# A new order of work in latent attention, its transfers, and five later borders of a two-block transformer kernel

## The diff under test

Latent attention: the units of the first pair run in the order 0, 1, 4, 2, 3, 5, 6 under a new numbering (units 2 and 3 are the keys now, 4 the rotated queries), and in all pairs the keys come before the rotated queries. The four pieces of the output projection that stand in the attention steps move from steps 11 to 14 to steps 10, 11, 13 and 14; one split moves forward. GpSimd writes only the heads (16 rows of 384) to DRAM at first and repeats them into the 3 MB later, once the first chunk of the first feed-forward layer is done; it loads the norm vectors once half of the attention steps are done. The additions of a bias that GpSimd made in the feed-forward layers and in windowed attention are VectorE's now. Double norm: the split comes ahead of a root and its inverse. The transposes of the gates stand after the first features of the first mLSTM head. Whole-head transposes of differential attention stand after the scores. Last border: one half of the low halves is made in two parts. Last chunk: the second chunks of the two halves of the last product are split over 1024 columns, which is what they hold, and products of the first half stand after the last split.

```diff
+    heads = nc.dram_tensor("heads", (16, 3 * P), F32, kind="Internal").ap()
+    def units_in_order(i):
+        return (0, 1, 4, 2, 3, 5, 6) if i == 0 else range(PAIR_UNITS)
+    def unit_number(i, u):
+        return PAIR_UNITS * i + tuple(units_in_order(i)).index(u)
...
+        if isinstance(c, int) and c in (CHUNKS - 3, CHUNKS - 1):
+            return 1024
...
 (tensor, latent attention)
-                keys = u in (3, 4)
+                keys = u in (2, 3)
...
-        for u in range(2, PAIR_UNITS):
+        for u in (4, 2, 3, 5, 6):
             pair_unit(0, u)
...
-            if 10 < j < 15:
-                output_part(j - 11)
+            if j in PART_STEPS:
+                output_part(PART_STEPS.index(j))
...
 (tensor, mLSTM)
+            if first:
+                gates_by_token()
...
 (tensor, differential attention)
-            if j >= 6 and j % T == 2:
-                diff_by_feature((j - 6) // T)
             diff_weights(j)
             if j + 2 < DIFF_STEPS:
                 diff_scores(j + 2)
+            if j >= 6 and j % T == 2:
+                diff_by_feature((j - 6) // T)
...
 (scalar, double norm)
+        split(BASE["if"][0])
         then_root("pre", 1)
-        split(BASE["if"][0])
...
 (vector, latent attention)
         pair_max(1)
-        pair_unit(1, 2)
+        pair_unit(1, 3)
         pair_normal(0)
...
-            if j in (1, 5):
+            if j in (1, 5, 9):
                 split(c0 + 4 + j // 2)
...
-            if j in (2, 6, 9, 10):
-                split(c0 + (5 + (j // T) * 2 if j < 9 else j - 1))
+            if j in (2, 6, 10):
+                split(c0 + (5, 7, 9)[j // T])
...
 (vector, double norm)
             if t == 1:
+                split(c)
                 if n == 3:
                     root_inverse("pre", 1)
-                split(c)
...
 (vector, feed-forward and windowed attention)
+                    if first:
+                        plus_bias(j, Y, s_(before + "_y"))
...
+        for t in range(2):
+            plus_bias(t, X, s_("ln1_x"))
...
 (vector, last border)
-                lo_half("post", 0, range(4), NG2, ALU.mult)
+                lo_half("post", 0, (0, 1), NG2, ALU.mult)
+                root_inverse("post", 2)
...
+                lo_half("post", 0, (2, 3), NG2, ALU.mult)
                 root_inverse("post", 3)
...
 (vector, last chunk)
-                    elif n == 2 and h == 0:
-                        if t == 3:
-                            split(c + 3)
-                        else:
-                            first_half(t - 1)
-                    elif n == 2:
-                        if t == 0:
-                            first_half(2)
-                            first_half(3)
+                    elif n == 2 and h == 0 and t < 3:
+                        continue
+                    elif n == 2 and h == 0 and t == 3:
+                        split(c + 3)
+                        first_half(0)
+                        first_half(1)
+                    elif n == 2 and h:
+                        if t < 2:
+                            first_half(t + 2)
                         add_normed(t)
...
 (gpsimd)
-        load_gb(a["ln_mix_g"][0], a["ln_mix_b"][0])
         pool.wait_ge(consts_done, 1)
-        pool.dma_start(scr, HEADS_T.unsqueeze(1).broadcast_to([16, P, 3 * P])).then_inc(s_("toeplitz_out"), 16)
+        pool.dma_start(heads, HEADS_T).then_inc(s_("heads_out"), 16)
+        pool.wait_ge(s_("pair_hi"), 8)
+        load_gb(a["ln_mix_g"][0], a["ln_mix_b"][0])
+        pool.wait_ge(s_("heads_out"), 16)
+        pool.wait_ge(chunk_done, BASE["mlp0"][0] + 1)
+        pool.dma_start(scr, heads.unsqueeze(1).broadcast_to([16, P, 3 * P])).then_inc(s_("toeplitz_out"), 16)
```

More of the change, by code:

```diff
@@ L238, in slot @@
         return c % 2
+    def units_in_order(i):
+        return (0, 1, 4, 2, 3, 5, 6) if i == 0 else range(PAIR_UNITS)
+    def unit_number(i, u):
+        return PAIR_UNITS * i + tuple(units_in_order(i)).index(u)
     def wait_unit(e, i, u):
-        if u in (4, 6):
-            e.wait_ge(chunk_done, BASE["pair"][0] + 2 * i + (1 if u == 4 else 2))
+        at = unit_number(i, u) - PAIR_UNITS * i
+        if at in (4, 6):
+            e.wait_ge(chunk_done, BASE["pair"][0] + 2 * i + (1 if at == 4 else 2))
         else:
-            e.wait_ge(s_("pair_f"), 5 * i + min(u, 4) + 1)
+            e.wait_ge(s_("pair_f"), 5 * i + min(at, 4) + 1)
     def unit_bank(n):
@@ L308, in weights_use @@
     def weights_use(j):
-        return BASE["diff"][3] + j + max(0, (j - 2) // T)
+        return BASE["diff"][3] + j + max(0, (j - 3) // T)
     def by_feature_use(h):
-        return BASE["diff"][3] + (DIFF_STEPS + HEADS - 1 if h == HEADS - 1 else 5 * h + 6)
+        return BASE["diff"][3] + (DIFF_STEPS + HEADS - 1 if h == HEADS - 1 else 5 * h + 7)
     def wait_tok(e, t, g, c):
@@ L339, in build @@
     M_T, M_KR = cut(9112, 2, S), cut(8600, S)
-    PAIRS, PAIR_STEPS, PAIR_UNITS, PAIR_AHEAD = 4, 16, 7, 11
+    PAIRS, PAIR_STEPS, PAIR_UNITS, PAIR_AHEAD, PART_STEPS = 4, 16, 7, 11, (10, 11, 13, 14)
     C_N = cut(6040, T, QR + KVR)
@@ L743, in pair_unit @@
             c = c0 + 2 * i + (1 if u >= 5 else 0)
-            sl, n = slot(c), PAIR_UNITS * i + u
+            sl, n = slot(c), unit_number(i, u)
             bank = B[unit_bank(n)]
@@ L763, in pair_unit @@
             else:
-                keys = u in (3, 4)
+                keys = u in (2, 3)
                 nk, x0 = (2, 3) if keys else (3, 0)
-                at = P * (u - 3) if keys else P * u
+                at = P * (u - 2) if keys else P * min(u, 2)
                 wh, wl = (grid(w[sl], 2, 256, 1152) if keys else grid(w[sl], 3, 384) for w in (WH, WL))
@@ L772, in pair_unit @@
                     r = mm3(bank[:], wh[:, k, at:at + P], wl[:, k, at:at + P], YH[:, x0 + k, :], YL[:, x0 + k, :], k == 0, k == nk - 1)
-            r.then_inc(chunk_done if u in (4, 6) else s_("pair_f"), 1)
+            r.then_inc(chunk_done if n - PAIR_UNITS * i in (4, 6) else s_("pair_f"), 1)
         def pair_scores(j):
@@ L779, in pair_scores @@
             if q == 0:
-                for u in (3, 4):
-                    pe.wait_ge(*unit_taken(PAIR_UNITS * i + u))
+                for x in (3, 4):
+                    pe.wait_ge(*unit_taken(PAIR_UNITS * i + x))
                 pe.wait_ge(s_("qr_ready"), i + 1)
@@ L983, in _, with gates_by_token @@
         features(BASE["ml"][0], slot(BASE["ml"][0]), XH, XL, BASE["ml"][2] // 2)
[L984 to L990, removed]
+        def gates_by_token():
+            u0 = BASE["if"][3]
+            for m, src in enumerate((G_U, G_EM)):
+                b = (u0 + m) % 2
+                pe.wait_ge(c_free[b], (u0 + m) // 2)
+                pe.wait_ge(s_("if_g"), 1)
+                for t in range(T):
+                    r = nc.tensor.transpose(C[b][:, tok(t)], src[:, tok(t)], ident[:])
+                r.then_inc(s_("if_t"), 1)
         def head_transposed(name, i, src):
@@ L1034, in after_head, with mlstm_head @@
             head_transposed(name, i, L_H)
-        def mlstm_head(i, ahead):
+        def mlstm_head(i, ahead, first=False):
             c = c0 + 4 * i
             features(c + 1, slot(c0 + 1), XH, XL, rb // 2 + 3 * i + 1)
+            if first:
+                gates_by_token()
             for j in range(2):
@@ L1054, in mlstm_head @@
             after_head("ml", "mix0", i, ahead)
-        with pe.Fori(0, 3) as i:
+        mlstm_head(0, True, True)
+        with pe.Fori(1, 3) as i:
             mlstm_head(i, True)
@@ L1334, in pair_unit @@
             wait_unit(act, i, u)
-            n = PAIR_UNITS * i + u
+            n = unit_number(i, u)
             bank = B[unit_bank(n)]
@@ L1367, in _ @@
         latents_hi((3, 4))
-        pair_unit(0, 3)
+        pair_unit(0, 2)
         pair_unit(0, 5)
@@ L1374, in _ @@
         pair_exp(1)
-        pair_unit(1, 3)
+        pair_unit(1, 2)
         for j in range(PAIR_STEPS):
@@ L1380, in _ @@
                 split(c0 + 4 + j // 2, more=16 * 2 + 192 + 64 * (j // T))
+            elif j == 9:
+                split(c0 + 8)
             if j + 2 < PAIR_STEPS:
                 pair_exp(j + 2)
-            for u in us:
-                if u in (0, 5) and us[0] == u:
+            for u in us[:1]:
+                if u in (0, 2, 5):
                     pair_unit(i, u)
             pair_hi(j)
-            for u in us[1:]:
-                if u in (0, 3, 5):
-                    pair_unit(i, u)
-            if j in (2, 6, 9, 10):
-                split(c0 + (5 + (j // T) * 2 if j < 9 else j - 1))
+            if j in (2, 6, 10):
+                split(c0 + (5, 7, 9)[j // T])
         def splits(c0, n):
@@ L1737, in _ @@
         for j in range(DIFF_STEPS):
+            diff_weights(j)
             if j >= 6 and j % T == 2:
                 diff_hi((j - 6) // T)
-            diff_weights(j)
             if j + 2 < DIFF_STEPS:
@@ L1941, in pair_unit @@
```

(37 more changed lines are left out.)

## The program it belongs to

```python
def _mla(x, w_in, g_q, g_kv, w_uq, w_uk, w_uv, w_o, pos):
    h = x @ w_in
    c_q = _rmsnorm(h[..., :384], g_q)
    c_kv = _rmsnorm(h[..., 384:640], g_kv)
    k_r = _rope(h[..., 640:], pos)
    q = jnp.einsum('bsr,rhd->bshd', c_q, w_uq)
    ...   # causal softmax attention of 8 heads, keys and values from c_kv
    return o @ w_o

def first_block(x, ...):
    for l in range(2):
        y = _mla(x, ...) if l == 0 else _swa(x, ...)   # _swa adds rel_bias[bucket(dist)]
        x = _layernorm(alpha * x + y, ln_mix_g[l], ln_mix_b[l])
        x = _layernorm(alpha * x + jnp.square(relu(x @ w_up[l])) @ w_down[l], ln_mlp_g[l], ln_mlp_b[l])

def second_block(x, ...):
    h = rmsnorm(x, g[0])
    ...   # mlstm (with input and forget gates), diff_attention, retention; gated sum y
    x = x + rmsnorm(y @ w_out, g[1])
    a, u = split(rmsnorm(x, g[2]) @ w_ffn_in)
    x = x + rmsnorm((silu(a) * u) @ w_ffn_out, g[3])
```

## Where the time went without the edit

| what | before |
|---|---|
| time, median of 3 runs (lowest to highest) | 2512.05 us (2510.0 to 2512.78) |
| time of the profiled execution | 2508.56 us |
| its span | 2506.8 us |
| TensorE (PE) busy | 2432.2 us, 97% |
| VectorE (DVE) busy | 1127.8 us, 45% |
| ScalarE (ACT) busy | 886.5 us, 35% |
| PE busy in 0 to 100, 100 to 200 us of the span | 77.45, 92.24 us |
| PE busy in 700 to 800, 1100 to 1200 us | 91.47, 92.67 us |
| PE busy in 1800 to 1900, 1900 to 2000, 2400 to 2500 us | 96.13, 96.25, 96.54 us |
| toeplitz<-Y on GpSimd's queue (3072 KB), issue to landing | 34.4 us |
| GB<-in_ln_mix_g and GB<-in_ln_mix_b (512 KB each) | 4.2 and 5.3 us |

### One profiled run, no edit

The page is one execution under the profiler, slowest core; times in us unless marked ns, Lnnn a source line. Parts: engine busy times, 40 slices in busy tenths (PEclk is TensorE's granted clock), DMA queues, the critical chain, the costliest instruction groups (busy, mean ns, idle before and its releaser), DMA issues.

```text
span 2506.8 us, 29388 instructions
## 1 busy us (share of the span) xinstructions
PE 2432.2 (97%) x11724; PEld 2012.2 (80%) x11724; DVE 1127.8 (45%) x1524; ACT 886.5 (35%) x1449; POOL 108.6 (4%) x157
## 2 busy tenths in 40 slices
PE   8799999999989999998999999999999999999998
PEld 7578888888878888887888888888877788888886
DVE  4456533346656444347554322232346524433334
ACT  4233332233534232225344323332245524522223
POOL 3000200002000100000000000010000000000000
PEclk9899999999989999999999999999999999999999
DMA  5421433223202322332222232222321122332231
GB/s 160 79 68 51 135 101 100 96 90 109 78 18 84 118 95 90 101 101 68 69 82 75 94 101 84 84 76 92 90 66 51 56 96 79 106 101 85 99 101 67
DMA packets 177014, 218.99 MB, mean 87 GB/s; under 512 B 9971, under 2 KB 131008, under 8 KB 176784
## 3 DMA queue, kind: packets, MB, share of 16 engines
q1 hardware_dynamic: 173152, 204.82, 25.5%
q0 software_dynamic: 3760, 12.73, 2.3%
HBM read 212.28 MB, written 5.24 MB: 87 GB/s over the span
## 4 chain that ended last, share of the span: by engine, by line
PE 90%; DVE 5%; ACT 2%; DMA 1%; issue 1%; SPq 0%; DVEq 0%; ACTq 0%
PE A L521 46%; PE B L521 41%; DVE WL L1853 1%; DMA RAW<-in_mla_w_uv 1%; PE C L521 1%; ACT WH L1268 1%; DVE Y L2043 1%; PE C L943 0%; PE C L1158 0%; PE C L801 0%; DVE ar L1921 0%; DMA X<-in_x 0%; DVE st L2024 0%; PE C L999 0%; DVE XL L1868 0%
## 5 line engine op out<-in xcount | busy, mean ns | idle before, releaser
L1853 DVE TENSOR_TENSOR WL<-RAW,WH 128x2048 fp32r<-128x2048 f32 (+2 forms) x197 | 446.1, 2265 | 663.2 <-ACT WH L1268 663.2
L1268 ACT ACTIVATE WH<-RAW 128x2048 fp32r<-128x2048 f32 (+2 forms) x197 | 368.7, 1872 | 619.5 <-PE A L521 554.4
L521 PE MATMUL B<-XH,WH 128*128 128x512 f32 (+1 forms) x1432 | 543.0, 383 | 2.3 <-DVE WL L1853 1.0
L521 PE MATMUL B<-XH,WL 128*128 128x512 f32 (+1 forms) x1432 | 535.0, 378 | 0.0
L521 PE MATMUL B<-XL,WH 128*128 128x512 f32 (+1 forms) x1432 | 521.0, 380 | 4.3 <-DVE XL L1868 4.2
L521 PE MATMUL A<-WH,YH 128*128 128x512 f32 x944 | 368.0, 390 | 3.9 <-DVE WL L1853 2.3
L521 PE MATMUL A<-WH,YL 128*128 128x512 f32 x944 | 367.4, 389 | 0.0
L521 PE MATMUL A<-WL,YH 128*128 128x512 f32 x944 | 367.4, 389 | 0.0
L521 PEld LDWEIGHTS B<-XH,WH 128*128 128x128 f32 x1432 | 269.2, 188 | 70.5 <-issue 14.1
L521 PEld LDWEIGHTS B<-XH,WL 128*128 128x128 f32 x1432 | 269.3, 188 | 50.5
L521 PEld LDWEIGHTS B<-XL,WH 128*128 128x128 f32 x1432 | 261.1, 190 | 53.6 <-DVE XL L1868 5.8
(11 more groups left out here) (303 smaller groups left out, 2152.1 us busy)
## 6 DMA issues: line engine op xcount, KB each, us to landing
RAW<-in_w_in SPq DMA_DIRECT2D x33, 1024.0 KB, 5.1
RAW<-in_mlp_w_up SPq DMA_DIRECT2D x32, 1024.0 KB, 5.4
RAW<-in_mlp_w_down SPq DMA_DIRECT2D x32, 1024.0 KB, 5.0
RAW<-in_w_in SPq DMA_DIRECT2D x48, 512.0 KB, 4.5
RAW<-in_w_ffn_in SPq DMA_DIRECT2D x22, 1024.0 KB, 5.1
RAW<-in_w_ffn_out SPq DMA_DIRECT2D x10, 1024.0 KB, 5.0
RAW<-in_mla_w_o SPq DMA_DIRECT2D x4, 1024.0 KB, 5.1
RAW<-in_swa_w_q SPq DMA_DIRECT2D x4, 1024.0 KB, 5.3
```

The lines of the kernel that those rows point to most:

```text
L521: return nc.tensor.matmul(dst, l, r, start=first, stop=last)
L1268: nc.scalar.activation(WH[s][:, 0:n], RAW[s][:, 0:n], ACT.Copy).then_inc(hi_ready, 1)
L1853: tt(WL[s][:, 0:n], RAW[s][:, 0:n], f32(WH[s][:, 0:n]), ALU.subtract).then_inc(lo_ready, 1)
```

## Expected

The prediction took the kernel as bound by TensorE, busy 97% of the span. Its terms summed to 31 us of gain, less 4 for waits that turn into new ones, giving 2485 us, range 2476 to 2496.

## On the chip

The kernel needs nearly the same time, 0.4% less.

| what | before | after |
|---|---|---|
| median of 4 runs each (lowest to highest) | 2511.03 us (2506.92 to 2512.78) | 2496.08 us (2494.65 to 2497.04) |
| ratio of the fast runs | | 0.996, 95% interval 0.9941 to 0.998 |
| time of the profiled execution, its span | 2508.56, 2506.8 us | 2496.92, 2495.1 us |
| PE busy | 2432.2 us | 2433.2 us |
| toeplitz (3072 KB), issue to landing | 34.4 us, from Y | 15.6 us, from heads |

What follows compares the result with a forecast made beforehand.

Steps and rivals of the forecast that it cites:

- Late value weights make the hole: Latent attention: a 256 KB value-weight transfer, 26.9 us beside the 3 MB write and norm vectors, makes TensorE wait 10.1 us.
- Taking the rotation off VectorE's way ahead of the first normalisation gains there: Latent attention: the rotation no longer delays VectorE before the first normalisation of the weights; no separate size given.
- 4 us of gain from the new order in the rest of the stage: Latent attention: the new order gains 4 us in the rest of the stage, part of 18 us.
- 4 us of clock regained around the hole: Latent attention: about 4 us of clock, a fifth of the slice 90 to 100 and part of 70 to 80.
- Double norm, 3 us: Double norm: VectorE no longer stands from 1134.2 until ScalarE's high half of 1135.61 is done, 3 us.
- Gate transposes, 2 us: Gate transposes, at the first mLSTM head: the wait of 2.1 us goes.
- Whole-head transposes, 4 us: Differential attention: most of a 5.6 us wait goes, say 4, since the scores now run ahead of the transposes.
- Last border 1 us, end 3 us: Last border 1 us; end 3 us, the last split being halved and products no longer ahead of it.
- The 3 MB write starves the feed-forward layer: Strongest way to lose: the moved write starves the first feed-forward layer's weights, TensorE stands 30 us or more; 2520 us.
- 4 us off for waits that turn into new ones, such as the bias additions: Whole kernel: 4 us deducted for waits that become new ones, such as bias additions VectorE takes from GpSimd.

## Looking back

### Why the forecast of 2485 us was off

The main cause: the new order put six VectorE instructions of a rotation, 4.2 us, right ahead of the split and the score maxima that PE's next projection hangs on. PE's waits for the copy at the end of that chain grew from 2.4 to 11.9 us in latent attention. With the rotation put back at its old place in all pairs, and the rest of the change kept, those waits came to 3.7 us and the kernel took 2483.94 us, against 2496.08 with it; with the split alone moved behind the maxima and the rotation left, it took 2483.07 us. The moved transfers did their part, about 9 us: with them alone put back, the changed kernel took 2505.12 us. Measured at the start of the second half of the stage's output projection, the transfers gave 8.9 us and the new order took 5.6 back (203.91 before, 209.54 with the order alone, 200.65 with both). That leaves 3.3 us where 18 were forecast: the transfers had been put at 14 and the order at 4 in gain. Of the 12 and 13 us by which these two variants are faster than the changed kernel, only a part is in latent attention (5.7 and 9.0 us); the others are a higher clock in stretches of the same program, and why it was higher was not tested.

- *Late value weights make the hole.* Right. The forecast laid the 10.1 us that PE waits, and the low clock behind them, to a 256 KB transfer that took 26.9 us beside the 3 MB write. After the change the same transfer took 2.6 us and the wait is 1.3 us. With the transfers alone put back early the 256 KB took 27.90 us, the wait was 9.7 us and the kernel took 2505.12 us, 9 us more. The size was too large: 10 us of idle time and 4 of clock were put down for it, and the stage gained 8.9 us by the moved transfers, or 9.0 with the rotations at their old place.
- *Taking the rotation off VectorE's way ahead of the first normalisation gains there.* Right but small. With the rotations at their old place and the transfers moved, PE waited 3.5 us for that normalisation; in the changed kernel it waited 1.3.
- *4 us of gain from the new order in the rest of the stage.* This is the step that failed, and it failed in its sign: the order made the stage 5.6 us longer. The forecast looked at where the rotation left and not at where it went: its new place is one step ahead of a serial chain through VectorE (normalise, copy, split, maxima) and ScalarE (exponentials, then the copy that frees PE's bank). From one such copy to the next the kernel before took 30.5 and 31.5 us, the changed one 33.2 and 34.4. With the split alone moved behind the maxima the longest wait fell from 4.1 to 1.9 us and the kernel took 2483.07 us. The Trainium skill says on the page "PSUM — Partial Sum Buffer", section "Engine vs sequencer instructions", that the queues of ScalarE, VectorE and GpSimd are strictly first in, first out. The trace agrees: in the third pair PE had finished the values at 124.63, and ScalarE copied them at 129.01, right behind exponentials for which it had stood 5.88 us.
- *4 us of clock regained around the hole.* It was regained and lost again: up to the second half of the output projection PE was busy 173.4 us for the same matmuls, against 172.3 before. The mean granted clock went from 0.86 to 0.93 in 60 to 110 us and from 0.96 to 0.92 in 110 to 200 us, behind the new gaps. In the slow stretch at 70 to 73 us of the kernel before, 128x512 matmuls start every 0.43 us and not every 0.23, which is the 1.2 GHz level beside 2.4. The Trainium skill, page "TensorE: Matmul & The Clock Gate", section "What's actually happening", has these two levels and ties them to how busy PE has been; the rows agree, as PE had stood still for 2.25 us up to 61.6 and for 1.61 us up to 68.8.
- *Double norm, 3 us.* It gave 3.6: from the last product of the second feed-forward layer to the first features behind the double norm it took 57.5 us after 61.2. The four variants of the changed kernel, which leave this part alone, took 57.5 to 59.2. The split no longer waits behind ScalarE's root; PE's wait for the low halves there fell from 3.3 to 1.7 us.
- *Gate transposes, 2 us.* Wrong: 1.9 us were lost. The 2.1 us were charged to the transposes' input, but the next features could not have started earlier either, since ScalarE frees their banks only behind the same exponential. Now they wait 2.6 us, for ScalarE's copy out of the bank, so the wait changed its name and grew by 0.5. The other 1.4 is a dip of the clock (0.95 in 1160 to 1170, 0.88 in 1170 to 1180). The kernel with all rotations back did not have it there: it has the transposes at their new place too, and from the features behind the double norm to the long run behind the mLSTM heads it took 247.1 us (1387.98 - 1140.85), against 246.6 before and 248.5 in the changed kernel.
- *Whole-head transposes, 4 us.* The 5.6 us that PE waited for them are gone from the list of its waits, though waits of 1.3 us for other work came in (1.5 us after 0.2). 3.0 us show in the stage's time, with a clock of 0.97 for 1.00 in 1800 to 1860. With all rotations of latent attention back, where the clock there was 1.00, the same stretch gave 4.6 us, so the size was right and the dip cost 1.6.
- *Last border 1 us, end 3 us.* They gave 1.0 and 2.4. PE's wait of 2.3 us for the last split is gone, and VectorE's closing chain stays as it was.
- *The 3 MB write starves the feed-forward layer.* It did not. PE is busy 30.00 of 30 us in 270 to 300 with the DMA engines 50% busy, and 20.00 of 20 in 250 to 270 at 82%; the write landed in 15.6 us.
- *4 us off for waits that turn into new ones, such as the bias additions.* The allowance was too small and looked in the wrong place. From the second half of latent attention's output projection to the last product of the second feed-forward layer, where VectorE now makes these additions, it took 891.0 us after 891.4. The new waits are the 9.5 us at ScalarE's copy.

In sum latent attention gave 3.3 us for 18, the gates -1.9 for 2, the other terms 10.0 for 11, and the stretch between 0.3. These are 11.7 us by the profiled spans, against 31 less the 4 taken off.

### What to carry to other kernels

When a piece of work is moved off one critical wait, follow what stands behind it at its new place, on its own engine and on the engine after that, up to the bank or buffer that it frees: here 4.2 us of VectorE in the wrong place took back 5.6 of the 8.9 us that the moved transfers brought in latent attention. Ahead of a chain like maxima, exponentials, copy, anything that is not needed at once (the split of weights for later) belongs behind it: that move alone brought the waits from 11.9 to 6.1 us with the rotation where it was. A wait named after one engine can hide a second one that ends at the same time, and moving the first alone then gains nothing: the 2.1 us at the gates' transposes became 2.6 us at the next features.

### What the runs showed of the hardware that was not expected

- The same 3 MB with broadcast rows took 34.4 us with 16 partitions of SBUF as its source and 15.6 us with 24 KB of DRAM as its source; they ran beside different transfers, so the source alone was not isolated. A 256 KB transfer on the other queue took 26.9 and 27.90 us beside the first and the norm vectors, and 2.6 us without them.
- The granted clock of an unchanged stretch with nearly the same waits (690 to 750 us) was 0.80, 0.86 and 0.97 in three kernels that differ only in latent attention: the changed one, the one with all rotations back and the one with the split behind the maxima. Windowed attention with the end of the layer before it took 192.7, 190.0 and 185.2 us in them. By the windows that is up to 10 us of full clock in 60, though only a part of it lies on busy time: the time from the start of the output projection's second half to the end of the span was 2294.5 us in the changed kernel (2495.1 - 200.65), 2288.9 with all rotations back (2483.8 - 194.93) and 2287.0 with the split behind the maxima (2478.6 - 191.61). Sub-percent differences between kernels hold such shares, and so may the spread of the kernel before, from 2501.47 to 2511.45 us: its fastest run had a mean clock of 0.993, its slowest 0.989.
